# Splitting the low-half subtractions of the FFN weight chunks between VectorE and GpSimd, and moving the gate's tail behind the next pair's start

## The chip, the cores and the metric

The kernel runs on one core of one Trainium2 chip. The metric is the device time of the execution in microseconds, taken as the median of a few executions.

## What is computed

One decoder layer of a hybrid trunk is computed for 16 meta tokens, 256 prompt tokens and 8 decode tokens, all in float32. The part that the change touches is the convolutional gated FFN, with a model width of 2048 and an FFN width of 5632:

```python
def _conv_ffn(x, buf, w_up, conv_w, conv_b, w_down):
    T = x.shape[1]
    h = jnp.einsum('btd,df->btf', x, w_up)
    hp = jnp.concatenate([buf.astype(h.dtype), h], axis=1)
    c = conv_b + conv_w[0] * hp[:, 0:T]
    for i in range(1, CONV_WIDTH):
        c = c + conv_w[i] * hp[:, i:i + T]
    gate, val = jnp.split(c, 2, axis=-1)
    y = jnp.einsum('btf,fd->btd', jax.nn.silu(gate) * val, w_down)
    return y, hp[:, -(CONV_WIDTH - 1):]

def _layer(x, ...):
    ...
    x = x + _rmsnorm(jnp.einsum('btm,md->btd', mix, w_o), g_mix_post)
    f, new_conv = _conv_ffn(_rmsnorm(x, g_ffn_pre), conv_buf, w_up, conv_w, conv_b, w_down)
    x = x + _rmsnorm(f, g_ffn_post)
```

## The kernel before

Tokens lie along the free axis and features on the 128 partitions. All weights stream through the core once, in 362 chunks of up to 128 x 1024 numbers (8 blocks of 128 x 128), numbered without a gap: the indexer, the other input projections (from C_PROJ), the output projection (from C_WOP and C_WOA), the up projection (from C_UP, 176 chunks) and the down projection (from C_DOWN, 96 chunks). The matmuls run in a format of fewer mantissa bits, so each float32 factor is split into a high and a low half, and a product is three matmuls: high by high, low activation by high weight, high activation by low weight (lines 1356, 1357 and 1359). A chunk of 8 blocks is thus 24 matmuls.

A chunk passes four stages, each through a ring of RING = 4 slots. SyncE's queue loads it into raw (line 447). ScalarE rounds it into hi (hi_chunk, line 400); this waits for the load and until TensorE has used the chunk that lay four places before. Then one engine computes lo = raw - hi (lo_chunk, line 408): GpSimd (POOL) or VectorE (DVE). TensorE waits for lo in stream_tile through lo_wait, which also tells SyncE when a raw slot can be loaded again. lo_wait knows which engine made which chunk: the first 8 and all from C_PROJ to C_UP + 2 are POOL's, the rest are DVE's, counted by the semaphores lo_pool and lo_dve.

In the up stage a pair r is 4 chunks and two output tiles, v = 0 (gate) and v = 1 (value), of two chunks each; TensorE writes them to two banks in turn, and a tile may start only when the tile two before has been read out by scaled_up (line 1250). There are FT = 44 pairs. Three engines work on a pair in an order written out by hand:

- ScalarE: hi of the chunk C_UP + 4r + 4, the high half of the gated product of pair r - 1 (g_hi, line 835), hi of + 5, the bias step conv_bias of tile 0 (line 828), hi of + 6, Silu (line 849), hi of + 7, conv_bias of tile 1.
- DVE: lo of + 4, the low half g_lo of pair r - 1 (line 1274), scaled_up of tile 0 and a small copy (lines 1250 and 1253), lo of + 5, the two convolution taps (line 1261) and the addition of the decode state (line 1264) of tile 0, lo of + 6, scaled_up of tile 1, lo of + 7, the taps of tile 1, and the product of the two tiles (line 1292).
- POOL has nothing to do in the up and down stages before the final normalisation. Its last work ahead of them is lo of the first three up chunks and 16 additions to the residual (line 618).

Inside the taps each instruction waits for the one before it (st.link). act[:, 0] and act[:, 1] are one buffer each, so conv_bias of tile 0 waits on ScalarE for g_lo of the pair before.

In the down stage a tile is 6 chunks (8 or 7 blocks each), and DVE makes lo of all of them. Before that stage ScalarE issues the load of the residual, x2 (line 861), once g_hi of the last pair is done, and DVE waits for it (line 1307) before it touches any lo chunk of the stage beyond the first four.

Of the kernel before, what the change touches and what calls it, by code (L numbers as in the profile page):

```python
# [45 lines left out]
KM = D_MODEL // P  # L46
# [4 lines left out]
FT = D_FF // P  # L51
# [20 lines left out]
C_PROJ = C_IQ + 16  # L72
C_WOP = C_PROJ + 40
C_WOA = C_WOP + 16
C_UP = C_WOA + 16
# [10 lines left out]
X_PARTS = [0, 2, 4, 8, 12, 16]  # L86
KEEP = 24
EARLY = 8
UP_POOL = 3
U0, K0, V0, Q0 = 0, 8, 10, 12  # L90


# [50 lines left out]
def build_program(nc, a):  # L143
# [239 lines left out]
    def lo_wait(eng, r, cj):  # L383

        if isinstance(r, int) and 4 * r + cj < EARLY:
            eng.wait_ge(lo_pool, 4 * r + cj + 1)
        elif cj < C_PROJ:
            eng.wait_ge(lo_dve, 4 * r + cj - EARLY + 1)
        elif cj < C_UP or (isinstance(r, int) and 4 * r + cj < C_UP + UP_POOL):
            eng.wait_ge(lo_pool, 4 * r + EARLY + cj - C_PROJ + 1)  # L390
        else:
            eng.wait_ge(lo_dve, 4 * r + C_PROJ - EARLY + cj - C_UP - UP_POOL + 1)

    def hi_chunk(act_eng, r, cj, width=CW):

# [32 lines left out]
    def down_width(cj):  # L428
        i = (cj - C_DOWN) % 6
        return (DOWN_CUT[i + 1] - DOWN_CUT[i]) * P  # L430

    with nc.Block() as block:
# [7 lines left out]
        def _(sp):  # L440
# [113 lines left out]
            def load_up(r):  # L554
                for j in range(4):
                    load(r, C_UP + j, a["w_up"][2 * r + j // 2, :, (j % 2) * CW:(j % 2 + 1) * CW])

            load_up(0)
            load_up(1)
            with sp.Fori(2, FT) as i:  # L560
                load_up(i)

            def load_down(i, t):
# [17 lines left out]
        def _(pool):  # L581
# [28 lines left out]
            with pool.Fori(0, (C_UP - C_WOP - 12) // 4) as i:  # L610
                for j in range(4):
                    lo_chunk(pool, nc.gpsimd, lo_pool, i, C_WOP + 12 + j)
            for j in range(UP_POOL):
                lo_chunk(pool, nc.gpsimd, lo_pool, 0, C_UP + j)
            pool.wait_ge(x1_loaded, 64)
            for k in range(KM):
                pool.wait_ge(o_scaled, k + 1)
                nc.gpsimd.tensor_tensor(x1[:, k, L:], x1[:, k, L:], part[:, k, L:], ALU.add).then_inc(xt_ready, 1)
            pool.wait_ge(rms_ready, 4)
            for n, (k0, k1) in enumerate(Y_POOL):  # L620
                scale_rms(nc.gpsimd, k0, k1).then_inc(o_scaled_pool, 1)
# [261 lines left out]
        def _(dve):  # L883
# [329 lines left out]
            for j in range(KM):  # L1213
                dve.wait_ge(chunk_used, C_WOA + j + 1)
                nc.vector.tensor_tensor(part[:, j, L:], bank[(T_WOA + j) % 2][:, L:T], part[:, j, L:],
                                        ALU.add).then_inc(o_ready, 1)
                if j:
                    add_squares(KM + j, squares[(j - 1) % 2], L)
                if j == 10:
                    conv_state()  # L1220
            dve.wait_ge(o_ready, KM)
            add_squares(2 * KM, squares[(KM - 1) % 2], L)
            inv_rms(2, L)
# [44 lines left out]
                else:  # L1268
                    ins.then_inc(conv_ready, 1)

            def gated_low(r):

                dve.wait_ge(g_hi_ready, r + 1)
                nc.vector.tensor_tensor(g_lo[:, bass.ds(r, 1), :], act[:, 0:1, :],
                                        g_hi[:, bass.ds(r, 1), :].bitcast(F32),
                                        ALU.subtract).then_inc(g_lo_ready, 1)

            def ffn_pair(r, p, last=False, first=False):

                widths = [down_width(C_DOWN + j) if last else CW for j in range(4)]  # L1280
                lo_chunk(dve, nc.vector, lo_dve, r, C_UP + 4, widths[0])
                if not first:
                    gated_low(r - 1)
                scaled_up(r, p, 0)
                lo_chunk(dve, nc.vector, lo_dve, r, C_UP + 5, widths[1])
                conv_taps(r, 0, p)
                lo_chunk(dve, nc.vector, lo_dve, r, C_UP + 6, widths[2])
                scaled_up(r, p, 1)
                lo_chunk(dve, nc.vector, lo_dve, r, C_UP + 7, widths[3])
                conv_taps(r, 1, p)  # L1290
                dve.wait_ge(silu_ready, r + 1)
                nc.vector.tensor_tensor(act[:, 0, :], act[:, 0, :], act[:, 1, :], mul).then_inc(gate_ready, 1)

            STEPS_PER_PAIR = 7
            ffn_pair(0, 0, first=True)
# [6 lines left out]
            st.turn = 0  # L1302
            st.n = n0 + (FT - 2) * STEPS_PER_PAIR
            ffn_pair(FT - 1, 1, last=True)
            gated_low(FT - 1)
            st.link(nc.vector.memset(sumsq[:, :], 0.0))
            dve.wait_ge(x2_loaded, 16)

            def down_out(i, t, r, tail=False):
                for j in range(6):  # L1310
                    cj = C_DOWN + RING + 6 * t + j
                    if not (tail and t == 1 and j >= 2):
                        lo_chunk(dve, nc.vector, lo_dve, r, cj, down_width(cj))
                n = 2 * i + t
                dve.wait_ge(chunk_used, 4 * r + C_DOWN + 6 * (t + 1))
                nc.vector.tensor_scalar(o2[:, bass.ds(n, 1), :], bank[(T_DOWN + t) % 2][:, N_META:T].unsqueeze(1),
                                        par[:, bass.ds(G4 + n, 1)], None, mul).then_inc(o_ready, 1)
                dve.wait_ge(sq_ready, 3 * KM + n + 1)
                nc.vector.tensor_tensor(sumsq[:, N_META:], sumsq[:, N_META:], sq[:, t, N_META:], ALU.add).then_inc(sq_used, 1)
                dve.wait_ge(sq_used, 3 * KM + n)  # L1320
# [434 lines left out]
```

## Time and profile before

| what | value |
|---|---|
| median of 3 runs | 1317.09 us (1309.47 to 1318.54) |
| the profiled execution | 1309.47 us, span 1307.6 us |
| mean granted TensorE clock | 0.966 |
| TensorE busy | 1221.1 us, 93% of the span |
| DVE busy | 851.2 us, 65% |
| ScalarE busy | 557.7 us, 43% |
| POOL busy | 283.5 us, 22% |

The page gives the busy time of each engine over the whole span. The profiled execution is the fastest of the three, 7.6 us below their median, and 1.9 us of its time lie outside the span.

### The profile page before, as it was taken

Reading aid. Unit: us, or ns where it says so; the run is one execution under the profiler, and the core shown is the slowest. Engines: PE = TensorE matmul, PEld = TensorE weight load, DVE = VectorE, ACT = ScalarE, POOL = GpSimd, SP = SyncE. Lnnn points to the kernel's source line nnn. Section 1 sums busy time; section 2 is a strip of 40 time slices with the busy share of each in tenths; the row PEclk is TensorE's granted clock in tenths of the full one; section 3 lists DMA queues with packets and bytes.
Section 4 is the critical chain, followed back from the end, with each engine's and each line's share of the span. In section 5 each row is a group of like instructions: output and inputs, shape, how many; then the busy total and the mean of one; then the engine's idle time right before and its main releaser. Section 6 shows DMA issues by size and latency. Waiting matters only on the chain.

```text
span 1307.6 us, 26077 instructions
## 1 busy us (share of the span) xinstructions
PE 1221.1 (93%) x9183; PEld 1152.6 (88%) x9183; DVE 851.2 (65%) x1485; ACT 557.7 (43%) x786; POOL 283.5 (22%) x156
## 2 busy tenths in 40 slices
PE   7469997999999989999999999999999899999993
PEld 7358897986765977999999999999999899999993
DVE  7247779988810369777777777777777544444444
ACT  6123232255521447545554555455555333343331
POOL 5732576565531763000000000000000000000002
PEclk8768999999989999999999999999999999999997
DMA  8546676764564634555555555555555666666651
GB/s 278 209 129 219 201 246 208 246 214 146 178 208 148 219 114 153 190 180 176 176 174 182 176 176 176 180 178 174 173 184 173 217 180 184 181 178 178 185 148 66
DMA packets 81096, 238.66 MB, mean 183 GB/s; under 512 B 9312, under 2 KB 28992, under 8 KB 78720
## 3 DMA queue, kind: packets, MB, share of 16 engines
q1 hardware_dynamic: 75024, 225.40, 53.8%
q10 hardware_dynamic: 4832, 10.35, 2.3%
q0 software_dynamic: 1200, 2.40, 0.6%
q8 instruction: 23, 0.38, 0.1%
q14 instruction: 17, 0.14, 0.0%
HBM read 231.54 MB, written 24.16 MB: 196 GB/s over the span
## 4 chain that ended last, share of the span: by engine, by line
PE 78%; DVE 13%; issue 3%; ACT 2%; DMA 2%; another core or an unknown queue 1%; ACTq 0%; SPq 0%; DVEq 0%; POOL 0%; POOLq 0%
PE bank L1356 24%; PE bank L1357 24%; PE bank L1359 24%; PE bank L1546 2%; DVE Ws L1022 2%; DVE top8s L1021 2%; DVE mixed L1062 1%; DVE part L1228 1%; DMA raw<-in_w_in 1%; DVE k_lo L420 1%; DMA x<-xscr 1%; PE bank L1402 1%; DVE sumsq L946 1%; ACT hi L400 0%
## 5 line engine op out<-in xcount | busy, mean ns | idle before, releaser
L1356 PE MATMUL bank<-h_hi,hi 128*128 128x266 f32 (+1 forms) x2096 | 609.5, 291 | 14.6 <-DVE vT L1086 4.7
L1359 PE MATMUL bank<-h_hi,lo 128*128 128x266 f32 (+1 forms) x2096 | 606.9, 290 | 1.8 <-issue 1.8
L1357 PE MATMUL bank<-h_lo,hi 128*128 128x266 f32 (+1 forms) x2096 | 606.4, 289 | 1.0 <-issue 1.0
L400 ACT ACTIVATE hi<-raw 128x1024 fp32r<-128x1024 f32 (+2 forms) x362 | 375.3, 1039 | 527.7 <-PE bank L1359 511.2
L408 DVE TENSOR_TENSOR lo<-raw,hi 128x1024 fp32r<-128x1024 f32 (+1 forms) x279 | 332.7, 1195 | 204.6 <-ACT hi L400 165.4
L1356 PEld LDWEIGHTS bank<-h_hi,hi 128*128 128x128 f32 x2096 | 402.0, 192 | 21.5 <-POOL lo L408 9.8
L1357 PEld LDWEIGHTS bank<-h_lo,hi 128*128 128x128 f32 x2096 | 400.6, 191 | 1.2 <-issue 1.1
L1359 PEld LDWEIGHTS bank<-h_hi,lo 128*128 128x128 f32 x2096 | 400.0, 191 | 1.8 <-issue 1.8
L408 POOL TENSOR_TENSOR lo<-raw,hi 128x1024 fp32r<-128x1024 f32 (+1 forms) x83 | 202.8, 2448 | 175.5 <-ACT hi L400 175.4
L1356 PE MATMUL bank<-g_hi,hi 128*128 128x264 f32 x704 | 200.1, 284 | 4.4 <-DVE lo L408 4.4
L1357 PE MATMUL bank<-g_lo,hi 128*128 128x264 f32 x704 | 201.0, 285 | 0.0
L1359 PE MATMUL bank<-g_hi,lo 128*128 128x264 f32 x704 | 200.1, 284 | 0.0
L426 POOL TENSOR_TENSOR o<-o,rms 128x528 f32<-128x528 f32 (+1 forms) x2 | 4.4, 2202 | 786.8 <-DVE rms L941 786.8
L1356 PEld LDWEIGHTS bank<-g_hi,hi 128*128 128x128 f32 x704 | 133.3, 189 | 4.6 <-DVE lo L408 4.6
L1359 PEld LDWEIGHTS bank<-g_hi,lo 128*128 128x128 f32 x704 | 133.1, 189 | 0.0
L1357 PEld LDWEIGHTS bank<-g_lo,hi 128*128 128x128 f32 x704 | 132.7, 189 | 0.0
L1261 DVE SCALAR_TENSOR_TENSOR act<-up,par,act 128x256 f32<-128x256 f32 x176 | 84.7, 481 | 12.3 <-DVE act L1261 0.2
L1250 DVE TENSOR_TENSOR up<-bank,rms 128x266 f32<-128x266 f32 x88 | 38.2, 434 | 28.4 <-PE bank L1359 28.4
L828 ACT ACTIVATE act<-up,par 128x264 f32<-128x264 f32 x88 | 52.3, 594 | 2.1 <-DVE up L1250 2.1
L1402 PE MATMUL bank<-ikT,short 64*128 64x128 f32 (+1 forms) x64 | 15.5, 388 | 24.7 <-issue 24.4
L1021 DVE MAX8 top8s<-Ws 8x8 f32<-8x1025 f32 x31 | 37.5, 1211 | 0.4
L1022 DVE MATCH_REPLACE8 Ws<-top8s,Ws 8x1025 f32<-8x1025 f32 x31 | 37.2, 1200 | 0.0
(243 smaller groups left out, 882.6 us busy)
## 6 DMA issues: line engine op xcount, KB each, us to landing
raw<-in_w_up SPq DMA_DIRECT2D x176, 512.0 KB
raw<-in_w_in SPq DMA_DIRECT2D x56, 512.0 KB
raw<-in_w_down SPq DMA_DIRECT2D x64, 448.0 KB
raw<-in_w_o SPq DMA_DIRECT2D x32, 512.0 KB
raw<-in_w_down SPq DMA_DIRECT2D x32, 512.0 KB
kscr<-in_cache_k SPq DMA_DIRECT2D x64, 128.0 KB
vscr<-in_cache_v SPq DMA_DIRECT2D x64, 128.0 KB
mixed<-kscr SPq DMA_DIRECT2D x8, 1024.0 KB, 7.2
```

The source lines that it names most:

```text
L400: nc.scalar.activation(hi[:, s, 0:width], raw[:, s, 0:width], ACT.Copy).then_inc(hi_ready, 1)
L408: ops.tensor_tensor(lo[:, s, 0:width], raw[:, s, 0:width], hi[:, s, 0:width].bitcast(F32), ALU.subtract).then_inc(done, 1)
L828: nc.scalar.activation(act[:, v, :], up[:, p, v, CONV - 1:], ACT.Identity, scale=par[:, bass.ds(CWT + 4 * FT + f, 1)], bias=par[:, bass.ds ...
L1021: st.link(nc.vector.max(top8s[:, :], src))
L1022: st.link(nc.vector.match_replace(Ws[:, :], top8s[:, :], src, NEG))
L1250: nc.vector.tensor_tensor(up[:, p, v, :], bank[(T_UP + v) % 2][:, L:T], rms[:, L:], mul).then_inc(up_ready, 1)
L1261: st.link(nc.vector.scalar_tensor_tensor(act[:, v, 0:SEQ], up[:, p, v, i:i + SEQ], par[:, bass.ds(CWT + 2 * FT * i + f, 1)], act[:, v, 0:S ...
L1356: mm(out, w_hi, x_hi[:, k, first:], start=(opens and done == 0), stop=False)
L1357: mm(out, w_hi, x_lo[:, k, first:], start=False, stop=False)
L1359: last = mm(out, w_lo, x_hi[:, k, first:], start=False, stop=(closes and done == total))
L1402: last = mm(o, iq[:, 2 * p + e, q0:q0 + nq], ikT[:, 0:nk], start=True, stop=True)
L1546: last = mm(o, probsT[:, n, cols], v_slot(b)[:, n, :], start=False, stop=(n == PAGES - 1))
```

## The change

Even-numbered lo chunks of the up and down stages go to POOL, odd-numbered ones stay on DVE. The chunk C_UP + 1 goes from POOL to DVE, into the loop over the output projection's tiles. On DVE the taps of tile 1, the product and g_lo of a pair move to the start of the next pair (the new function gated), and the taps of tile 0 come ahead of lo of + 5. POOL gets two loops that follow its additions to the residual: two chunks for each pair, then the even chunks of the down stage. lo_wait counts accordingly. ScalarE's and TensorE's own orders stay as they are, and SyncE's loop over the pairs starts one pair earlier with the same waits.

```diff
--- before.py
+++ after.py
@@ -86,7 +86,6 @@
 X_PARTS = [0, 2, 4, 8, 12, 16]
 KEEP = 24
 EARLY = 8
-UP_POOL = 3
 U0, K0, V0, Q0 = 0, 8, 10, 12
 
 
@@ -386,10 +385,12 @@
             eng.wait_ge(lo_pool, 4 * r + cj + 1)
         elif cj < C_PROJ:
             eng.wait_ge(lo_dve, 4 * r + cj - EARLY + 1)
-        elif cj < C_UP or (isinstance(r, int) and 4 * r + cj < C_UP + UP_POOL):
+        elif cj < C_UP:
             eng.wait_ge(lo_pool, 4 * r + EARLY + cj - C_PROJ + 1)
+        elif (cj - C_UP) % 2 == 0:
+            eng.wait_ge(lo_pool, 2 * r + EARLY + C_UP - C_PROJ + (cj - C_UP) // 2 + 1)
         else:
-            eng.wait_ge(lo_dve, 4 * r + C_PROJ - EARLY + cj - C_UP - UP_POOL + 1)
+            eng.wait_ge(lo_dve, 2 * r + C_PROJ - EARLY + (cj - C_UP + 1) // 2)
 
     def hi_chunk(act_eng, r, cj, width=CW):
 
@@ -556,8 +557,7 @@
                     load(r, C_UP + j, a["w_up"][2 * r + j // 2, :, (j % 2) * CW:(j % 2 + 1) * CW])
 
             load_up(0)
-            load_up(1)
-            with sp.Fori(2, FT) as i:
+            with sp.Fori(1, FT) as i:
                 load_up(i)
 
             def load_down(i, t):
@@ -610,12 +610,18 @@
             with pool.Fori(0, (C_UP - C_WOP - 12) // 4) as i:
                 for j in range(4):
                     lo_chunk(pool, nc.gpsimd, lo_pool, i, C_WOP + 12 + j)
-            for j in range(UP_POOL):
+            for j in (0, 2):
                 lo_chunk(pool, nc.gpsimd, lo_pool, 0, C_UP + j)
             pool.wait_ge(x1_loaded, 64)
             for k in range(KM):
                 pool.wait_ge(o_scaled, k + 1)
                 nc.gpsimd.tensor_tensor(x1[:, k, L:], x1[:, k, L:], part[:, k, L:], ALU.add).then_inc(xt_ready, 1)
+            with pool.Fori(1, FT) as i:
+                for j in (0, 2):
+                    lo_chunk(pool, nc.gpsimd, lo_pool, i, C_UP + j)
+            with pool.Fori(0, KM // 2) as i:
+                for j in range(0, 12, 2):
+                    lo_chunk(pool, nc.gpsimd, lo_pool, 3 * i, C_DOWN + j, down_width(C_DOWN + j))
             pool.wait_ge(rms_ready, 4)
             for n, (k0, k1) in enumerate(Y_POOL):
                 scale_rms(nc.gpsimd, k0, k1).then_inc(o_scaled_pool, 1)
@@ -1218,6 +1224,8 @@
                     add_squares(KM + j, squares[(j - 1) % 2], L)
                 if j == 10:
                     conv_state()
+                if j == 13:
+                    lo_chunk(dve, nc.vector, lo_dve, 0, C_UP + 1)
             dve.wait_ge(o_ready, KM)
             add_squares(2 * KM, squares[(KM - 1) % 2], L)
             inv_rms(2, L)
@@ -1268,8 +1276,11 @@
                 else:
                     ins.then_inc(conv_ready, 1)
 
-            def gated_low(r):
-
+            def gated(r, p):
+
+                conv_taps(r, 1, p)
+                dve.wait_ge(silu_ready, r + 1)
+                nc.vector.tensor_tensor(act[:, 0, :], act[:, 0, :], act[:, 1, :], mul).then_inc(gate_ready, 1)
                 dve.wait_ge(g_hi_ready, r + 1)
                 nc.vector.tensor_tensor(g_lo[:, bass.ds(r, 1), :], act[:, 0:1, :],
                                         g_hi[:, bass.ds(r, 1), :].bitcast(F32),
@@ -1278,18 +1289,13 @@
             def ffn_pair(r, p, last=False, first=False):
 
                 widths = [down_width(C_DOWN + j) if last else CW for j in range(4)]
-                lo_chunk(dve, nc.vector, lo_dve, r, C_UP + 4, widths[0])
                 if not first:
-                    gated_low(r - 1)
+                    gated(r - 1, 1 - p)
                 scaled_up(r, p, 0)
+                conv_taps(r, 0, p)
                 lo_chunk(dve, nc.vector, lo_dve, r, C_UP + 5, widths[1])
-                conv_taps(r, 0, p)
-                lo_chunk(dve, nc.vector, lo_dve, r, C_UP + 6, widths[2])
                 scaled_up(r, p, 1)
                 lo_chunk(dve, nc.vector, lo_dve, r, C_UP + 7, widths[3])
-                conv_taps(r, 1, p)
-                dve.wait_ge(silu_ready, r + 1)
-                nc.vector.tensor_tensor(act[:, 0, :], act[:, 0, :], act[:, 1, :], mul).then_inc(gate_ready, 1)
 
             STEPS_PER_PAIR = 7
             ffn_pair(0, 0, first=True)
@@ -1302,14 +1308,14 @@
             st.turn = 0
             st.n = n0 + (FT - 2) * STEPS_PER_PAIR
             ffn_pair(FT - 1, 1, last=True)
-            gated_low(FT - 1)
+            gated(FT - 1, 1)
             st.link(nc.vector.memset(sumsq[:, :], 0.0))
             dve.wait_ge(x2_loaded, 16)
 
             def down_out(i, t, r, tail=False):
-                for j in range(6):
+                for j in (1, 3, 5):
                     cj = C_DOWN + RING + 6 * t + j
-                    if not (tail and t == 1 and j >= 2):
+                    if not (tail and t == 1 and j >= 3):
                         lo_chunk(dve, nc.vector, lo_dve, r, cj, down_width(cj))
                 n = 2 * i + t
                 dve.wait_ge(chunk_used, 4 * r + C_DOWN + 6 * (t + 1))
```

## Rows read from the trace of the kernel before

**Rows 1.** The page: busy time of the engines; two of its costliest groups.
```profile
PE 1221.1 (93%) x9183; PEld 1152.6 (88%) x9183; DVE 851.2 (65%) x1485; ACT 557.7 (43%) x786; POOL 283.5 (22%) x156
...
L408 DVE TENSOR_TENSOR lo<-raw,hi 128x1024 fp32r<-128x1024 f32 (+1 forms) x279 | 332.7, 1195 | 204.6 <-ACT hi L400 165.4
...
L408 POOL TENSOR_TENSOR lo<-raw,hi 128x1024 fp32r<-128x1024 f32 (+1 forms) x83 | 202.8, 2448 | 175.5 <-ACT hi L400 175.4
```

**Rows 2.** Windows: stretch, its length, busy of each engine, clock, DMA share, GB/s.
```profile
510.00:540.00 30.00, 30.00 (x246) 30.00 (x244) 26.10 (x48) 18.40 (x25) 0.00 (x0) 1.00 0.74 243
540.00:1020.00 480.00, 480.00 (x3886) 480.00 (x3885) 361.38 (x649) 241.81 (x324) 0.00 (x0) 1.00 0.54 177
1020.00:1045.00 25.00, 20.64 (x160) 20.42 (x159) 11.21 (x18) 8.11 (x10) 0.00 (x0) 0.93 0.72 235
1045.00:1285.00 240.00, 240.00 (x1979) 240.00 (x1978) 111.31 (x117) 91.32 (x102) 0.00 (x0) 1.00 0.58 169
```

**Rows 3.** Waits from 540 to 1020 us: total, times, longest.
```profile
ACT hi L400 <- PE bank L1359: 225.9, 162, 1.6
...
DVE lo L408 <- issue: 4.2, 20, 0.3
```

**Rows 4.** Timeline of DVE, one pair of the up stage: start, duration, operation.
```profile
703.97 1.23 DVE L408 TENSOR_TENSOR lo<-raw,hi 128x1024 fp32r<-128x1024 f32 x1 [0.34 <-ACT hi L400]
705.11 1.11 DVE L1261 SCALAR_TENSOR_TENSOR act<-up,par,act 128x256 f32<-128x256 f32 x2
706.36 0.17 DVE L1264 TENSOR_TENSOR act<-act,cst 128x8 f32<-128x8 f32 x1
706.65 0.43 DVE L1292 TENSOR_TENSOR act<-act 128x264 f32<-128x264 f32 x1
707.29 1.22 DVE L408 TENSOR_TENSOR lo<-raw,hi 128x1024 fp32r<-128x1024 f32 x1 [0.21 <-issue]
708.43 0.42 DVE L1274 TENSOR_TENSOR g_lo<-act,g_hi 128x264 f32 x1
708.81 0.43 DVE L1250 TENSOR_TENSOR up<-bank,rms 128x266 f32<-128x266 f32 x1
709.38 0.17 DVE L1253 COPY uplast<-up 128x10 f32 x1
709.90 1.23 DVE L408 TENSOR_TENSOR lo<-raw,hi 128x1024 fp32r<-128x1024 f32 x1 [0.34 <-ACT hi L400]
```

**Rows 5.** Timeline of ScalarE in the same pair.
```profile
705.84 1.06 ACT L400 ACTIVATE hi<-raw 128x1024 fp32r<-128x1024 f32 x1 [1.41 <-PE bank L1359]
707.21 0.43 ACT L835 ACTIVATE g_hi<-act 128x264 f32 x1 [0.31 <-DVE act L1292]
...
709.77 0.59 ACT L828 ACTIVATE act<-up,par 128x264 f32<-128x264 f32 x1
```

**Rows 6.** Timeline of DVE, three operations beside a POOL operation, earlier stages.
```profile
223.32 2.25 DVE L1068 TENSOR_TENSOR mixed<-mixed,con 128x32 f32<-128x32 f32 x1
...
296.52 0.43 DVE L1141 TENSOR_TENSOR h_lo<-bank,h_hi 128x258 fp32r<-128x258 f32 x1 [0.73 <-ACT h_hi L763]
...
349.05 3.35 DVE L420 TENSOR_TENSOR k_lo<-mixed,k_hi 128x1024 fp32r<-128x1024 f32 x1
```

**Rows 7.** Timeline of POOL over the same moments.
```profile
223.04 2.49 POOL L408 TENSOR_TENSOR lo<-raw,hi 128x1024 fp32r<-128x1024 f32 x1 [0.35 <-ACT hi L400]
...
295.90 2.40 POOL L408 TENSOR_TENSOR lo<-raw,hi 128x1024 fp32r<-128x1024 f32 x1 [2.84 <-ACT hi L400]
...
348.94 2.38 POOL L420 TENSOR_TENSOR k_lo<-mixed,k_hi 128x1024 fp32r<-128x1024 f32 x1 [3.84 <-ACT k_hi L738]
351.28 3.38 POOL L408 TENSOR_TENSOR lo<-raw,hi 128x1024 fp32r<-128x1024 f32 x1
```

**Rows 8.** Timeline of DVE where the down stage begins.
```profile
1037.38 4.36 DVE L408 TENSOR_TENSOR lo<-raw,hi 128x896 fp32r<-128x896 f32 x4 [9.16 <-DMA x<-xscr]
```

**Rows 9.** Timeline of TensorE at the same place.
```profile
1038.52 0.59 PE L1356 MATMUL bank<-g_hi,hi 128*128 128x264 f32 x1 [4.36 <-DVE lo L408]
```

## The prediction

> **What bounds the kernel now.** I read the page first. TensorE is busy for 93% of the span, DVE for 65%, POOL for 22% [rows 1]. That is an average, so the windows come next. In the body of the up stage TensorE is busy for all 480 of 480 us at a granted clock of 1.00, while DVE works 361 us and POOL none; in the down stage TensorE again fills 240 of 240 us [rows 2]. The waits of the up stage agree: ScalarE's hi chunks wait 225.9 us in 162 waits, all for TensorE to use up a slot [rows 3], and TensorE itself has no wait there. So TensorE sets the pace: 162 chunks in 480 us [rows 3] are 2.96 us for a chunk, and four of them, a pair, 11.85 us (480 / 162 x 4). Outside the two bodies one wait stands out: where the down stage begins, TensorE stands 4.36 us [rows 9], because DVE's first lo chunk there waited 9.16 us for the load of x2 [rows 8].
>
> Two readings follow. Relieving DVE can't speed up a stage in which TensorE never waits. And what the change can take away is DVE's spare time of 25% (361 of 480 us), if it makes DVE slower rather than freer.
>
> **The change, part by part.** *The lo chunks.* POOL had 83 of 362 and DVE 279 [rows 1]. By the new loops POOL gets 83 - 1 + 43 x 2 + 8 x 6 = 216, DVE the other 146. A chunk costs DVE 1.14 us from start to next start (703.97 to 705.11) [rows 4] and POOL 2.40 us [rows 7]. Taken alone that is harmless: POOL has two chunks in 11.85 us and is 4.8 us busy.
>
> *The two engines side by side.* Rows from earlier stages show what the up stage of before can't, as POOL was idle there. A DVE subtraction of 128x1024, which takes 1.23 us alone [rows 4], took 3.35 us when it was asked for 0.11 us behind a POOL chunk that took 2.38 us: 2.12 us more. A DVE operation on only 32 columns took 2.25 us beside a POOL chunk, where 8 columns alone take 0.17 us [rows 4, 6, 7]. And the next POOL chunk, begun at 351.28 while that DVE subtraction was still running, took 3.38 instead of 2.40 us [rows 7]. So the two take turns, one whole operation after the other, when both inputs of DVE's operation lie in SBUF. Where one input comes from a PSUM bank, nothing is lost: 0.43 us beside a POOL chunk (296.52) [rows 6, 7], as the same kind takes alone [rows 4]. In the up stage scaled_up (line 1250) is of this free kind; lo, the taps, the state addition, the product and g_lo all have two SBUF inputs. So a POOL chunk that gets in ahead of one of them costs DVE 2.1 us.
>
> The Trainium skill says the same more strictly: the page SBUF — State Buffer (Terms, and the section on SBUF's two separate sides) calls the port pair of DVE and GpSimd an exclusive lock that is held for the full instruction. By that rule a POOL chunk would cost DVE all of its 2.40 us, and the sum below would be 8.7 + 4.8 = 13.5 us for a pair, some 71 us over 43 pairs. The rows show 2.12 us, as some of POOL's duration lies outside the exclusion; the sum goes by the rows.
>
> *DVE's chain for a pair in the new order*, each step from its start to the next start in [rows 4, 5]:
> - taps of tile 1 of the pair before, 1.25 (705.11 to 706.36); state addition 0.29; product 0.43, hand-over to ScalarE 0.13, g_hi 0.43, hand-over back about 0.05 (my estimate from the gap of 0.05 us or less between dependent steps): 1.04; g_lo 0.38. Together 2.96.
> - scaled_up of tile 0 is 0.43, conv_bias on ScalarE 0.59, two hand-overs 0.10: 1.12. Before, lo of + 5 filled this wait; now the taps follow at once and DVE waits.
> - taps of tile 0, 1.25, state addition 0.22, lo of + 5, 1.14: 2.61.
> - scaled_up of tile 1, 0.57 (708.81 to 709.38), copy 0.17, lo of + 7, 1.14: 1.88.
> - the loop's turn, 0.21 us every second pair [rows 3]: 0.10.
>
> That is 8.67 us, below TensorE's 11.85, with 3.2 us to spare. Two POOL chunks at 2.12 us each would make it 12.91. A part hides in the gaps of 0.15 us between linked operations, so I take 2.05 us: 8.67 + 4.10 = 12.77 us. The chain is then 0.92 us longer than TensorE's pair, and it closes on itself: ScalarE takes hi of + 6 right behind conv_bias of tile 0, so POOL asks for its chunk about 0.59 + 1.06 us and a hand-over (0.1 to 0.2 us, an estimate), 1.8 us in all, behind the start of conv_bias, just while DVE is in the taps, which start 0.64 and end 1.9 us behind it. The other chunk, + 4, comes in the taps or at the product of tile 1. Each time a link of the taps lets POOL in, and the rest of the taps, Silu, the product, g_hi and hi of + 5 (behind g_hi on ScalarE) are late by 2 us. Late next is lo of + 5, which TensorE needs first: TensorE will stand in line 1356 waiting for DVE's lo. Over 43 pairs: 0.92 x 43 = 39.6 us.
>
> Why it doesn't stay at TensorE's pace: with hi of + 4 at 705.84, its end at 706.90 and that hand-over, POOL would ask between 707.0 and 707.1; the product runs from 706.65 to 707.08 [rows 4, 5]. At TensorE's pace POOL would come just at the product's end. If the product is later by a few tenths (the loop's turn alone is 0.21), POOL gets in ahead of it, and once the chain is late it can't catch up, as 12.77 is more than 11.85. The stage also starts late: from 510 to 540 us DVE is 87% busy [rows 2].
>
> *The other edits.* C_UP + 1 on DVE in the output projection's loop costs 1.14 us in a stage where DVE mostly waits for TensorE; I cost it at nothing, at most 1.2 us if uncovered. SyncE's loop has the same waits, so 0. Its loads for + 4 and + 6 are released by POOL's end, about 1.2 us later than by DVE's, with DMA 54% busy [rows 2] and a slot's turn of four chunks: 0, and about 1 us once at the start if a load isn't covered. In the down stage POOL needs 3 x 2.1 us of a tile's 16 (6 of 96 chunks in 240 us are 15 to 16 us), and DVE 3.3 us: 0.
>
> *The x2 wait.* POOL doesn't wait for x2, so the first chunk behind it (the fifth of the stage) is there in time, and TensorE first stands at the sixth, 2.6 us later (a chunk of 7 blocks, 7/8 of 2.96). Against that, g_hi of the last pair, which releases the load, comes up to 2 us later behind a POOL chunk. Between a gain of 2.6 and nothing I take 1.5 us.
>
> Sum: 39.6 - 1.5 = +38.1 us. On the profiled execution's own time that is 1309.5 + 38.1 = 1347.6; on the median of the runs shown, 7.6 us above it, 1317.1 + 38.1 = 1355. I predict 1355.
>
> **The rivals.** *No loss (not slower).* POOL's chunks fall where DVE waits anyway: the round trip through g_hi (1.04 - 0.43 = 0.6 us) and the wait for conv_bias (0.7 us). If 0.9 us or more of the 4.1 us hides, the chain is at most 11.85 us and TensorE keeps its pace; the time is 1317.1 - 2.6 to 1317.1, say 1315. For it: the margin is 0.9 of 12.8 us, and at TensorE's pace the rhythm closes too if the product always comes first. Against it: a miss of tenths loses it for good. *Half a loss.* One of the chunks hides 0.6 us: 12.2 us for a pair, 0.35 x 43 = 15 us, less the 1.5: 1331. *A larger loss.* Each chunk costs its full 2.40 us, 13.5 us for a pair: +71 us, less the 1.5: 1386; or TensorE's clock falls to its lower level in the many short stands. The windows at the start of the down stage show 0.93 granted around a stand of 4.4 us [rows 2, 9]; the stands I expect are below 1 us, 43 of them, and a lower clock would partly hide under the chain. *Faster.* Nothing but the 4.36 us wait can be won: 1312, within 1%.
>
> **How the numbers follow.** Main case (1340 to 1375) 0.70; larger loss (1375 to 1390) 0.10; half a loss (1325 to 1340) 0.07; no loss 0.12; faster by over 1% 0.01. The range 1331 to 1380 leaves out no loss, what lies beyond, and half of the larger loss: about 0.2. A measurement of this kernel can tell about 1% (13 us) from no change. Slower by over 1% holds the first three but a little: 0.86; within 1%, no loss and that little: 0.13; faster: 0.01.
>
> **What would show it.** Right: TensorE waits some 40 times in line 1356 for DVE's lo, 0.6 to 0.9 us each, in a stage of 43 x 12.8 us; line 1264's mean rises from 0.17 us to about 1 us or line 1261's from 0.48 likewise; POOL's lo has 216 instructions, its mean above 2.45 us; the down stage stays at 240 us with no wait; the granted clock stays at 1.00. Wrong: TensorE still 100% busy from 540 to 1020 us would mean that POOL's chunks hide; DVE durations unchanged beside POOL would mean that the exclusion isn't one; a stage longer than 13.2 us a pair, or a clock below 0.97 in it, would mean the larger loss.

## The result, and the profile after

| | before | changed |
|---|---|---|
| median | 1314.32 us, 4 runs (1309.47 to 1318.54) | 1348.94 us, 4 runs (1346.17 to 1350.75) |
| the same kernel in a later comparison | 1310.52 us, 21 runs | 1347.42 us, 4 runs (1346.73 to 1351.18) |

The change makes the kernel slower: 1.029 of the time before, 95% interval 1.0253 to 1.0327, in the first comparison (+34.6 us), and 1.0279 (1.0235 to 1.0324) in the later one (+36.9 us).

The rows of the changed kernel come from the profiled execution of that later comparison, which took 1347.0 us with a span of 1345.2 us. The first one, with a span of 1313.1 us, lacks a slow stretch near 40 to 75 us: TensorE runs 226 matmuls there, 62 in the later profile and 54 in that of before. The timed runs of the first comparison have spans of 1344.3 to 1348.9 us, so they fit the later profile and not this one. The up stage of the two, from the first scaled_up to the last, is the same within 0.1 us (556.5 us).

The page, to be read beside [rows 1]:

```profile
PE 1230.4 (91%) x9183; PEld 1152.7 (86%) x9183; DVE 865.4 (64%) x1352; ACT 553.3 (41%) x786; POOL 595.5 (44%) x289
...
L409 POOL TENSOR_TENSOR lo<-raw,hi 128x1024 fp32r<-128x1024 f32 (+2 forms) x216 | 515.0, 2386 | 671.9 <-ACT hi L401 667.2
L1362 PE MATMUL bank<-h_hi,hi 128*128 128x266 f32 (+1 forms) x2096 | 612.6, 292 | 44.9 <-DVE lo L409 29.7
...
L409 DVE TENSOR_TENSOR lo<-raw,hi 128x1024 fp32r<-128x1024 f32 (+1 forms) x146 | 173.8, 1194 | 201.5 <-ACT hi L401 165.0
L1269 DVE SCALAR_TENSOR_TENSOR act<-up,par,act 128x256 f32<-128x256 f32 x176 | 175.9, 1000 | 41.0 <-ACT act L834 28.6
...
L1272 DVE TENSOR_TENSOR act<-act,cst 128x8 f32<-128x8 f32 x88 | 97.0, 1103 | 12.5 <-DVE act L1269 3.4
```

DVE makes 133 chunks fewer (279 before, 146 now), which are 159 us of work less, and yet is busy for 14 us more. The time has gone into the small operations: the state addition on 8 columns, 0.17 us by itself [rows 4], has a mean of 1.10 us, and a single instruction of the taps one of 1.00 us, where a linked pair of them took 1.11 us together [rows 4].

The windows over the start, the body of the up stage and the down stage, beside [rows 2]:

```profile
510.00:540.00 30.00, 26.96 (x214) 26.31 (x213) 24.96 (x33) 13.55 (x19) 11.36 (x5) 1.00 0.51 167
540.00:1050.00 510.00, 484.06 (x3831) 475.60 (x3832) 414.85 (x559) 233.68 (x319) 192.95 (x80) 1.00 0.51 165
1080.00:1320.00 240.00, 240.00 (x1970) 240.00 (x1970) 62.76 (x74) 91.42 (x102) 96.84 (x44) 1.00 0.59 174
```

A pair is 96 matmuls, so 3831 of them in 510 us are 12.78 us for a pair, against 11.86 before (3886 in 480 us). TensorE's clock is granted in full all the same. The down stage keeps its pace: 1970 matmuls in 240 us, 1979 before.

The waits from 540 to 1050 us, beside [rows 3] (total, times, longest):

```profile
POOL lo L409 <- ACT hi L401: 314.4, 79, 4.6
ACT g_hi L841 <- DVE act L1283: 153.4, 40, 3.8
ACT act L855 <- DVE act L1272: 104.0, 39, 2.7
PEld bank L1362 <- DVE lo L409: 35.9, 40, 1.5
DVE g_lo L1285 <- ACT g_hi L841: 28.6, 40, 0.7
PE bank L1362 <- DVE lo L409: 27.2, 40, 1.3
```

ScalarE's hi no longer waits for TensorE (225.9 us before). ScalarE now waits for DVE, at the product and at the state addition, and TensorE waits once in a pair for DVE's lo: 0.68 us in its matmuls, 0.90 us in its weight loads, which start first. The second is about what a pair has become longer.

DVE in one pair of the body, beside [rows 4], and POOL in the same pair:

```profile
701.89 1.11 DVE L1269 SCALAR_TENSOR_TENSOR act<-up,par,act 128x256 f32<-128x256 f32 x2 [0.62 <-ACT act L834]
703.14 2.13 DVE L1272 TENSOR_TENSOR act<-act,cst 128x8 f32<-128x8 f32 x1
705.19 1.21 DVE L409 TENSOR_TENSOR lo<-raw,hi 128x1024 fp32r<-128x1024 f32 x1
706.33 0.42 DVE L1258 TENSOR_TENSOR up<-bank,rms 128x266 f32<-128x266 f32 x1
...
707.07 1.22 DVE L409 TENSOR_TENSOR lo<-raw,hi 128x1024 fp32r<-128x1024 f32 x1
708.21 3.12 DVE L1269 SCALAR_TENSOR_TENSOR act<-up,par,act 128x256 f32<-128x256 f32 x2
711.47 0.17 DVE L1272 TENSOR_TENSOR act<-act,cst 128x8 f32<-128x8 f32 x1
711.76 0.43 DVE L1283 TENSOR_TENSOR act<-act 128x264 f32<-128x264 f32 x1
712.91 0.43 DVE L1285 TENSOR_TENSOR g_lo<-act,g_hi 128x264 f32 x1 [0.71 <-ACT g_hi L841]
...
714.71 1.12 DVE L1269 SCALAR_TENSOR_TENSOR act<-up,par,act 128x256 f32<-128x256 f32 x2 [0.70 <-ACT act L834]
```

```profile
702.84 2.40 POOL L409 TENSOR_TENSOR lo<-raw,hi 128x1024 fp32r<-128x1024 f32 x1 [4.56 <-ACT hi L401]
708.65 2.40 POOL L409 TENSOR_TENSOR lo<-raw,hi 128x1024 fp32r<-128x1024 f32 x1 [3.41 <-ACT hi L401]
```

The pair is 12.82 us long (701.89 to 714.71). Two operations of it are stretched, each beside one of POOL's chunks. The state addition of tile 0 takes 2.13 us instead of 0.17: the chunk got in at 702.84, just ahead of it. The taps of tile 1 take 3.12 us instead of 1.11: the chunk of 708.65 got in between the two linked instructions. POOL's own operations keep their 2.40 us. Everything behind on DVE is late: lo of + 5 at 705.19, for which TensorE stands, and the product, for which ScalarE waits 3.8 us (153.4 us in 40 waits).

Where the time went, by stages. The boundaries are DVE's last operation of the output's scaling, TensorE's first matmul of the down stage and DVE's last sum of squares; first before, then the changed kernel:

```profile
502.77 0.99 DVE L1228 SCALAR_TENSOR_TENSOR part<-part,par,rms 128x266 f32<-128x266 f32 x1
...
1023.07 0.28 PE L1356 MATMUL bank<-g_hi,hi 128*128 128x264 f32 x1
...
1286.53 0.43 DVE L1319 TENSOR_TENSOR sumsq<-sumsq,sq 128x264 f32<-128x264 f32 x1 [0.46 <-ACT sq L873]
```

```profile
498.96 0.98 DVE L1236 SCALAR_TENSOR_TENSOR part<-part,par,rms 128x266 f32<-128x266 f32 x1
...
1061.03 0.28 PE L1362 MATMUL bank<-g_hi,hi 128*128 128x264 f32 x1
...
1324.07 0.43 DVE L1325 TENSOR_TENSOR sumsq<-sumsq,sq 128x264 f32<-128x264 f32 x1 [0.46 <-ACT sq L879]
```

| stretch | before | changed | difference |
|---|---|---|---|
| ahead of the first boundary | 502.8 | 499.0 | -3.8 |
| up stage | 520.3 | 562.1 | +41.8 |
| down stage | 263.5 | 263.0 | -0.4 |
| the rest | 21.1 | 21.1 | 0 |
| span | 1307.6 | 1345.2 | +37.6 |

### The profile page after: what moved, and what is told of

Its sections match the earlier page's. It is cut to its first block, busy times and chain, and to the rows that moved or that the text cites. A ratio compares the mean times of both kernels' runs of the same rounds, so it can differ in the third digit from the quotient of the medians.

```text
span 1313.1 us, 26224 instructions
## 1 busy us (share of the span) xinstructions
PE 1225.9 (93%) x9183; PEld 1148.9 (87%) x9183; DVE 865.1 (66%) x1352; ACT 552.8 (42%) x786; POOL 596.7 (45%) x289
## 4 chain that ended last, share of the span: by engine, by line
PE 41%; DVE 34%; issue 13%; ACT 6%; DVEq 3%; DMA 1%; ACTq 1%; POOL 0%; SPq 0%; POOLq 0%
DVE act L1269 14%; PE bank L1362 12%; PE bank L1363 11%; PE bank L1365 11%; DVE lo L409 5%; DVE up L1258 3%; PE bank L1552 2%; ACT act L834 2%; DVE act L1283 1%; ACT g_hi L841 1%; PE bank L1408 1%; DVE part L1236 1%; DVE k_lo L421 1%; DVE act L1272 1%; DVE mixed L1068 1%
## 5 line engine op out<-in xcount | busy, mean ns | idle before, releaser
L409 POOL TENSOR_TENSOR lo<-raw,hi 128x1024 fp32r<-128x1024 f32 (+2 forms) x216 | 514.6, 2385 | 637.8 <-ACT hi L401 628.3
L409 DVE TENSOR_TENSOR lo<-raw,hi 128x1024 fp32r<-128x1024 f32 (+1 forms) x146 | 173.6, 1192 | 178.0 <-ACT hi L401 165.0
L1269 DVE SCALAR_TENSOR_TENSOR act<-up,par,act 128x256 f32<-128x256 f32 x176 | 175.9, 1000 | 40.9 <-ACT act L834 28.6
L1272 DVE TENSOR_TENSOR act<-act,cst 128x8 f32<-128x8 f32 x88 | 97.0, 1102 | 12.5 <-DVE act L1269 3.4
L841 ACT ACTIVATE g_hi<-act 128x264 f32 (+1 forms) x44 | 18.7, 425 | 166.8 <-DVE act L1283 166.8
L855 ACT ACTIVATE act<-act 128x264 f32<-128x264 f32 x44 | 18.7, 424 | 117.1 <-DVE act L1272 117.1
L1285 DVE TENSOR_TENSOR g_lo<-act,g_hi 128x264 f32 (+1 forms) x44 | 19.1, 434 | 31.0 <-ACT g_hi L841 31.0
```

Source lines behind the costliest of these rows:

```text
L409: ops.tensor_tensor(lo[:, s, 0:width], raw[:, s, 0:width], hi[:, s, 0:width].bitcast(F32), ALU.subtract).then_inc(done, 1)
L841: nc.scalar.activation(g_hi[:, bass.ds(r, 1), :], act[:, 0:1, :], ACT.Copy).then_inc(g_hi_ready, 1)
L1269: st.link(nc.vector.scalar_tensor_tensor(act[:, v, 0:SEQ], up[:, p, v, i:i + SEQ], par[:, bass.ds(CWT + 2 * FT * i + f, 1)], act[:, v, 0:S ...
L1272: ins = nc.vector.tensor_tensor(act[:, v:v + 1, SEQ:], act[:, v:v + 1, SEQ:], cst[:, 0, bass.ds(f, 1), :], ALU.add)
```

## The experiments

**Is it the order or the split?** The first kernel takes DVE's new order alone and leaves all chunks of the up stage beyond the first three on DVE; the second is the changed kernel with DVE's old order.

In order_only the function gated is that of the change, and the pair becomes:

```diff
                 if not first:
-                    gated_low(r - 1)
+                    gated(r - 1, 1 - p)
                 scaled_up(r, p, 0)
-                lo_chunk(dve, nc.vector, lo_dve, r, C_UP + 5, widths[1])
                 conv_taps(r, 0, p)
+                lo_chunk(dve, nc.vector, lo_dve, r, C_UP + 5, widths[1])
                 lo_chunk(dve, nc.vector, lo_dve, r, C_UP + 6, widths[2])
                 scaled_up(r, p, 1)
                 lo_chunk(dve, nc.vector, lo_dve, r, C_UP + 7, widths[3])
-                conv_taps(r, 1, p)
-                dve.wait_ge(silu_ready, r + 1)
-                nc.vector.tensor_tensor(act[:, 0, :], act[:, 0, :], act[:, 1, :], mul).then_inc(gate_ready, 1)
```

> The new order of the gate's tail on DVE, with every lo chunk of the FFN on DVE as before (POOL idle there). Turn-taking theory: the chain of a pair is 8.67 + 2 x 1.14 = 10.95 us, below TensorE's 11.85, so the time is that of before, within 5 us. Rival 'the order itself lengthens the chain': a loss of 15 us or more, with TensorE waiting for DVE's lo some 40 times.

Measured: 1310.9 us, 0.9995 (0.9964 to 1.0027). The window of the up stage:

```profile
540.00:1020.00 480.00, 480.00 (x3885) 480.00 (x3884) 361.65 (x650) 245.36 (x325) 0.00 (x0) 1.00 0.54 178
```

TensorE is busy for all 480 us again. The new order by itself costs nothing.

And split_only, against the changed kernel:

```diff
                 if not first:
-                    gated(r - 1, 1 - p)
+                    gated_low(r - 1)
                 scaled_up(r, p, 0)
-                conv_taps(r, 0, p)
                 lo_chunk(dve, nc.vector, lo_dve, r, C_UP + 5, widths[1])
+                conv_taps(r, 0, p)
                 scaled_up(r, p, 1)
                 lo_chunk(dve, nc.vector, lo_dve, r, C_UP + 7, widths[3])
+                conv_taps(r, 1, p)
+                dve.wait_ge(silu_ready, r + 1)
+                nc.vector.tensor_tensor(act[:, 0, :], act[:, 0, :], act[:, 1, :], mul).then_inc(gate_ready, 1)
```

> The split of the lo chunks between POOL and DVE as in the changed kernel, with DVE's old order of the gate. Turn-taking theory: the chain is 8.67 less about 0.7 (lo of + 5 fills the wait for conv_bias again) plus 4.1 = 12.1 to 12.8 us, so a loss of 10 to 40 us over before. Rival 'the order is the cause': the time of before.

Measured: 1360.66 us, 1.0372 (1.0322 to 1.0422), 48.8 us above the kernel before, more than the changed kernel and more than the 10 to 40 us that were expected. So the split alone brings the whole loss, and the new order gives some 11 us of it back (0.008 of 1312). A pair takes 12.93 us (3564 matmuls in 480 us). The expectation had the chain 0.7 us shorter in this order; the timeline shows DVE waiting 0.75 us for ScalarE's hi ahead of its second lo instead, as both chunks of POOL now fall into taps and Silu is late. The waits of TensorE from 540 to 1020 us name another releaser:

```profile
PE bank L1362 <- DVE up L1258: 30.8, 38, 0.9
```

In the old order it is not lo but scaled_up, which frees the bank, that comes too late behind the stretched taps.

**Is it POOL's reading beside DVE, or the place of the chunks?** The next two kernels keep every chunk where it was before, all on DVE. POOL only does work that nobody waits for, on a buffer of its own that nothing else uses, released by hi of + 4 and + 6 as in the changed kernel. In the first it is a subtraction of 128x1024 numbers. The computed output is not touched by it.

This is dummy_read:

```diff
+            nc.gpsimd.memset(spare[:, :], 0.0).then_inc(spared, 1)
+            with pool.Fori(1, FT) as i:
+                for j in (0, 2):
+                    pool.wait_ge(hi_ready, 4 * i + C_UP + j + 1)
+                    pool.wait_ge(spared, 2 * i + j // 2 - 1)
+                    nc.gpsimd.tensor_tensor(spare[:, :], spare[:, :], spare[:, :], ALU.subtract).then_inc(spared, 1)
```

> The kernel before, and two subtractions of 128x1024 on a spare SBUF buffer for each pair on POOL, paced like the lo chunks of the changed kernel; nobody waits for them and no lo chunk moves. Turn-taking theory: DVE's chain with all four lo chunks is about 8.67 - 0.7 + 2.3 = 10.3 us, with two POOL operations in it 14 us, so a loss of 70 to 100 us, more than the change's. Rival 'POOL's lo is late for TensorE or releases the load late': no loss, as nothing depends on this work.

Measured: 1356.41 us, 1.035 (1.0297 to 1.0402). Nobody waits for this work, and it costs 44.5 us. The window, then DVE beside it, and POOL:

```profile
540.00:1020.00 480.00, 453.55 (x3594) 445.71 (x3593) 437.92 (x599) 219.58 (x299) 142.21 (x75) 1.00 0.50 164
```

```profile
805.94 2.53 DVE L1269 SCALAR_TENSOR_TENSOR act<-up,par,act 128x256 f32<-128x256 f32 x2
```

```profile
806.30 1.90 POOL L626 TENSOR_TENSOR spare<-spare 128x1024 f32<-128x1024 f32 x1 [5.09 <-ACT hi L402]
```

The taps grow by 1.42 us (2.53 less 1.11) beside an operation of 1.90 us. That is less than a lo chunk costs, as this subtraction takes 1.90 us and not 2.40. It differs from lo in three ways: it has one buffer as both inputs, writes in place and writes plain float32; which of them makes it shorter wasn't varied. The expected 70 to 100 us were too high: they took 14 us for a pair with two operations at the price of lo, and measured are 12.82 us (3594 matmuls in 480 us). Two at 1.42 us leave 9.98 us for the chain without POOL, where the expectation had 10.3.

The second, dummy_write, has POOL write the same buffer without reading it, three fills in place of each subtraction:

```diff
+                    for _ in range(3):
+                        pool.wait_ge(spared, n)
+                        nc.gpsimd.memset(spare[:, :], 0.0).then_inc(spared, 1)
+                        n += 1
```

> As the run before, but POOL fills the spare buffer with three constant writes of 128x1024 (0.96 us each in the trace of before) in place of each subtraction. If the two engines exclude each other only where POOL reads SBUF: no loss, within 5 us. If any POOL access excludes DVE: a loss of 50 us or more.

Measured: 1312.03 us, 1.0011 (0.9987 to 1.0036). The window, then DVE's operations beside POOL's three fills:

```profile
540.00:1020.00 480.00, 480.00 (x3885) 480.00 (x3884) 388.18 (x647) 241.35 (x325) 226.21 (x238) 1.00 0.53 177
```

```profile
810.40 1.23 DVE L410 TENSOR_TENSOR lo<-raw,hi 128x1024 fp32r<-128x1024 f32 x1
811.54 0.43 DVE L1285 TENSOR_TENSOR g_lo<-act,g_hi 128x264 f32 x1
...
812.76 0.57 DVE L1264 COPY uplast<-up 128x10 f32 x1
```

```profile
810.34 2.97 POOL L628 MEMSET spare<- 128x1024 f32 x3 [2.96 <-ACT hi L402]
```

POOL is busy for 226 us here, more than with its two lo chunks (193 us in 510), and nothing is lost. Both inputs of lo and of g_lo lie in SBUF, and beside a fill they take 1.23 and 0.43 us, as they do alone [rows 4], where the subtraction of the same size took 3.35 us beside a subtraction of POOL [rows 6, 7]. So it isn't POOL's being busy that costs, but its reading SBUF. A POOL operation that reads one input only wasn't tried. Only the copy, which has one input, is held up by a fill: 0.57 us for 0.17 [rows 4]; DVE's busy time rises by 27 us, and its slack covers that. The Trainium skill, page SBUF — State Buffer, in the section on SBUF's two separate sides, draws the line at this place: a DVE operation with two SBUF inputs contends "only against a GpSimd op that reads SBUF", one in a 2-port mode with any. The traces agree: lo and g_lo keep their 1.23 and 0.43 us beside fills, and the taps take 2.53 us for 1.11 beside a subtraction. The taps themselves never fell beside a fill in this window, so that they would keep their time there is not shown.

**Does one chunk cost less?** Two kernels leave one chunk of a pair on POOL, + 4 or + 6, in the new order, and make all chunks of the down stage on DVE.

POOL's loop in pool_one4 (in pool_one6 it is (2,)):

```diff
             with pool.Fori(1, FT) as i:
-                for j in (0, 2):
+                for j in (0,):
                     lo_chunk(pool, nc.gpsimd, lo_pool, i, C_UP + j)
```

> The changed kernel with only the chunk + 4 of each pair on POOL; + 6 and the down stage's chunks go back to DVE. Turn-taking theory: the chain is 8.67 + 1.14 + 2.05 = 11.86 us, as long as TensorE's pair: the time of before, at most 8 us above. If the loss goes with the moved bytes or the number of POOL chunks alone: half of the change's loss, 15 to 20 us.

> The same with only the chunk + 6 of each pair on POOL, + 4 on DVE. Its POOL chunk is asked for right behind conv_bias of tile 0 and so always falls into the taps. Turn-taking theory: 8.67 + 1.14 + 2.05 plus up to 0.4 us of waiting for hi: 11.86 to 12.2 us a pair, a loss of 0 to 16 us.

Measured: 1321.4 us, 1.0069 (1.004 to 1.0098), and 1330.13 us, 1.0133 (1.0093 to 1.0173). The windows of the two, in this order:

```profile
540.00:1020.00 480.00, 480.00 (x3834) 475.67 (x3834) 386.17 (x599) 235.09 (x320) 94.70 (x40) 1.00 0.54 174
```

```profile
540.00:1020.00 480.00, 477.27 (x3784) 469.24 (x3783) 378.36 (x592) 231.72 (x316) 93.86 (x39) 1.00 0.51 172
```

A pair takes 12.02 us (3834 matmuls) and 12.18 us (3784). The prediction's chain gives 8.67 us for a pair without the two even chunks, 1.14 us more for each of them that DVE makes and 2.05 us more for each that POOL makes: 10.95 with none on POOL, 11.86 with one, 12.77 with two. Measured are 11.86 (TensorE's pace, as 10.95 lies below it), 12.02 or 12.18, and 12.78 us. One chunk already brings the chain to TensorE's 11.85 us, with nothing to spare. In pool_one4 the trace shows no wait of TensorE, whose busy share of 480 of 480 us hides that 52 matmuls fewer ran than before, but DVE's own pair there is 12.01 us long:

```profile
806.69 0.43 DVE L1284 TENSOR_TENSOR act<-act 128x264 f32<-128x264 f32 x1
807.84 0.43 DVE L1286 TENSOR_TENSOR g_lo<-act,g_hi 128x264 f32 x1 [0.71 <-ACT g_hi L842]
808.19 0.43 DVE L1259 TENSOR_TENSOR up<-bank,rms 128x266 f32<-128x266 f32 x1
...
809.56 1.11 DVE L1270 SCALAR_TENSOR_TENSOR act<-up,par,act 128x256 f32<-128x256 f32 x2 [0.62 <-ACT act L835]
...
819.85 0.43 DVE L1286 TENSOR_TENSOR g_lo<-act,g_hi 128x264 f32 x1 [0.71 <-ACT g_hi L842]
```

Two round trips in it are longer than the prediction had them: from the product to g_lo 1.15 us for 1.04 (806.69 to 807.84), and from scaled_up to the taps 1.37 for 1.12 (808.19 to 809.56). In pool_one6 DVE also waits 0.3 us for ScalarE's hi ahead of its last lo. Both losses lie a little beyond what was expected: 9 us (5 to 13) for at most 8, and 17 us (12 to 23) for at most 16.

**The down stage and the x2 wait.** down_only splits the chunks of the down stage alone; x2_late leaves all chunks as before and only moves DVE's wait for x2 from the start of the down stage to behind its last inv_rms, where x2 is first needed (POOL gets the same wait at its own first use).

```diff
             st.link(nc.vector.memset(sumsq[:, :], 0.0))
-            dve.wait_ge(x2_loaded, 16)
...
             inv_rms(4, N_META)
+            dve.wait_ge(x2_loaded, 16)
```

> The kernel before with only the down stage's even lo chunks on POOL. Theory: the wait for x2 moves from the fifth to the sixth chunk, a gain of 1 to 3 us and no new wait in the stage; the up stage as before. Rival: the split costs something in the down stage too.

> The kernel before with DVE's wait for x2 moved from ahead of the down stage's lo chunks to behind the last normalisation factor, where x2 is first read (POOL waits there too). Theory: TensorE's stand of 4.4 us and the slow clock behind it go: a gain of 4.4 to 6 us, 0.3 to 0.5%, faster than both kernels. Rival: the fifth chunk then waits for something else (its load or its hi) and the gain is below 2 us.

> The kernel before with DVE's wait for x2 moved behind the last inv_rms, once more, as the measure of the next run. Theory A (its gain of 4.4 us in the first call was TensorE's stand of 4.36 us at the start of the down stage): ratio 0.994 to 0.999, a gain of 2 to 5 us, and no stand of TensorE for DVE's lo at that place. Theory B (the gain was chance): ratio above 0.999.

Measured: down_only 1308.77 us, 0.9994 (0.9966 to 1.0022), where TensorE still stands 2.7 us for DVE's lo behind x2; the expected gain of 1 to 3 us is neither shown nor excluded. x2_late 1305.37 us, 0.9966 (0.9943 to 0.9989), and once more 1301.52 us, 0.9933 (0.9905 to 0.9962). The start of the down stage in its profile, to be read beside the third row of [rows 2]:

```profile
1020.00:1045.00 25.00, 25.00 (x208) 25.00 (x207) 13.40 (x19) 10.55 (x13) 0.00 (x0) 1.00 0.80 267
```

TensorE's stand is gone (25.00 of 25 us busy, 208 matmuls where 160 ran), and so is the lower clock behind it (1.00, not 0.93). At TensorE's pace of 0.12 us a matmul, 48 matmuls are 5.8 us, of which the stand itself is 4.36. The profiles agree: from the first matmul of the down stage to the end it is 278.7 us (1019.64 to 1298.3) where before it was 284.5 (1023.07 to 1307.6), 5.9 us less. The gain of 9 us in the second run, where 2 to 5 were expected, is thus more than the edit explains: that profile also reaches the end of the output's scaling 3.4 us sooner, in code that the edit leaves alone. The intervals of the two runs overlap. This is the fastest kernel of the study but for the next, which is level with it.

**The same exclusion in an earlier stage.** In the kernel before, three DVE operations of 704 columns (conv_state) run in a row behind tile 10 of the output projection, beside POOL's chunks, and TensorE stands 2.54 us at 467.54 for DVE to read out its bank. spread_x2_late is x2_late with these three behind tiles 6, 8 and 10.

```diff
-                if j == 10:
-                    conv_state()
+                if j in (6, 8, 10):
+                    conv_state((j - 6) // 2)
```

> The same as x2_late_again, and besides conv_state's three DVE operations of 704 columns, all at j = 10 of the output projection's loop in the kernel before, are spread over j = 6, 8 and 10. In the trace of before they take 0.90, 2.99 and 2.94 us there, the last two beside POOL's lo chunks, and TensorE stands 2.54 us at 467.54 for want of DVE's read-out. Theory A (the same exclusion between DVE and POOL as in the change, small enough here to be got round by the order): the stand goes, 2.5 to 4 us less than x2_late_again, some 1302 us. Theory B (the stand comes from the loads or from TensorE's own order): as x2_late_again within 1 us, and a stand of about the same length stays near there.

Measured: 1302.21 us, 0.9927 (0.9901 to 0.9953), level with x2_late_again. The window of that place, first before, then spread:

```profile
461.00:481.00 20.00, 15.83 (x113) 15.33 (x112) 10.41 (x14) 7.61 (x11) 12.34 (x5) 0.91 0.44 148
```

```profile
461.00:481.00 20.00, 18.38 (x151) 18.09 (x151) 8.84 (x18) 10.35 (x14) 12.65 (x5) 1.00 0.47 159
```

The stand went, and 151 matmuls ran there where 113 did. The stretch from the first k_lo (282.38 us; 279.12 in x2_late_again) to the last operation of the output's scaling is 216.5 us for 220.2, 3.8 us shorter in the profile. Yet that kernel came to the first k_lo 3.3 us later, so that both spans are alike (1297.8 and 1298.3). The expected 2.5 to 4 us are there in the stage and not in the time. Why the part ahead, whose code is the same, is longer stays open.

**The changed kernel once more.**

> The changed kernel once more, unaltered. Its first profiled execution lacks two waits of 16 us near 40 to 73 us that the profile of before has, so that the two can be compared only by stage: 517.5 to 561.7 us in the up stage and 262.8 to 259.9 us behind it, +41.3 us in all, where the timed runs gave +34.6. Theory A (the early waits come and go between executions, and the rest of the difference lies in stages that the change doesn't touch): ratio 1.025 to 1.033 as before, an up stage of 558 to 564 us with 40 or so waits of TensorE for DVE's lo, and the missing 7 us are found ahead of the up stage. Theory B (the rhythm of the up stage itself differs from one execution to the next): this profile's up stage is 553 to 557 us long, or its pair shorter than 12.8 us.

Measured: 1347.42 us, 1.0279 (1.0235 to 1.0324). The up stage is as long as in the first profile, so its rhythm doesn't vary. The missing microseconds lie ahead of it. One place is a stretch of 20 us, the same work in both, first before, then changed:

```profile
361.94:381.94 20.00, 20.00 (x114) 15.26 (x113) 4.97 (x16) 5.65 (x11) 8.38 (x4) 0.83 0.57 186
```

```profile
362.75:382.75 20.00, 20.00 (x127) 13.71 (x125) 5.07 (x16) 5.66 (x11) 8.41 (x4) 1.00 0.72 227
```

TensorE was granted 0.83 of its clock in the one and all of it in the other. From the first k_lo (281.94 and 282.75) to the end of the output's scaling, the changed kernel needs 4.6 us less (216.2 for 220.8), though its first edit, C_UP + 1 in the output projection's loop, comes near the end of that stretch. The change is not the cause: the first profile of the same changed kernel needs 220.0 us for this stretch (246.92 to 466.91), and pool_one4 216.1 us. These two short ones, of changed_again and pool_one4, are the ones with a granted clock of 1.00 in every window of 20 us of the stretch, though the stand of 2.54 us at tile 10 is in them too (465.29 in changed_again). In the other profiled executions of the study with the slow stretch near 40 us the first boundary lies anywhere from 497.5 to 508.1 us. So the -3.8 us are a difference between executions.

## Why the prediction was right

The forecast was +38.1 us; the timed runs gave +34.6 and +36.9, the profiles +37.6. The forecast of 1355 us in all lies 6 us above the 1348.9 measured, 3 of them because it stood on the median of three runs, 1317.1, which a fourth brought to 1314.3. The mechanism is right and most of its terms are; that the spans come so close to the sum is in part luck, as the start of the up stage cost 2 us more than forecast and the stages ahead of it happened to take 3.8 us less.

- *TensorE sets the pace, so relieving DVE gains nothing.* TensorE is busy for 480 of 480 us before and still is, with the same 3885 matmuls, in order_only and in dummy_write, where DVE works 27 us more. No run relieves DVE without putting work on POOL that reads SBUF.
- *The two engines take turns where DVE reads twice from SBUF and POOL reads.* Right, and shown by the pair of dummy kernels: two subtractions a pair that nobody needs cost 44.5 us, fills cost nothing. scaled_up, whose one input is a bank, stays at 0.42 us. The prediction had spoken of two-input operations only; the copy of line 1261 with one input is also held, 0.57 us beside a fill and 1.78 us in the row of the stage's start, where it was asked for behind a POOL chunk (507.65, below). No step hung on it, as in the body it never fell beside POOL.
- *A chunk on POOL costs DVE 2.05 us, the chain is 12.77 us for a pair.* Measured: 2.13 less 0.17 is 1.96, and 3.12 less 1.11 is 2.01 us; the pair 12.78 in the mean. Each of the two was 0.04 to 0.09 us cheaper than forecast. Against that two round trips were forecast too short: from the product to g_lo 1.15 us (711.76 to 712.91) for 1.04, and from scaled_up to the taps about 1.4 us for 1.12. The errors nearly cancel, so that the 12.77 is a little luckier than its parts. The rival of the full 2.40 us a chunk (13.5 us for a pair, 1386) is excluded by these rows.
- *Where the chunks fall.* As forecast: + 6 comes in at the end of the taps of tile 0, ahead of their state addition, and + 4 within the taps of tile 1.
- *The up stage, +39.6 us.* +41.8: 43 x 0.92 is the body (12.78 less 11.86), and 2.2 us more remain, for which the sum had no term. Most of them lie at its start: from 510 to 540 us 214 matmuls ran where 246 did before; 32 of them are 3.9 us, and 2.5 pairs at 0.92 us account for only 2.3. POOL makes two chunks in a row there (first row), and DVE's copy and taps stand beside them:

```profile
506.77 4.99 POOL L409 TENSOR_TENSOR lo<-raw,hi 128x1024 fp32r<-128x1024 f32 x2 [5.79 <-ACT hi L401]
```

```profile
507.65 1.78 DVE L1261 COPY uplast<-up 128x10 f32<-128x10 f32 x1
509.35 3.21 DVE L1269 SCALAR_TENSOR_TENSOR act<-up,par,act 128x256 f32<-128x256 f32 x2
```

- *The x2 wait, -1.5 us.* Mis-sized: the stand is 0.8 us shorter, and the down stage 0.4 us. Counted from the first matmul of the down stage, TensorE's stand begins 2.6 us later than before, as forecast, but the load of x2 is issued 2.0 us later (1066.98 less 1061.03 is 5.95, before 1027.04 less 1023.07 is 3.97). The prediction had named both ends, 2.6 and nothing, and its 1.5 was too near the first. The stand is 3.60 us now, 4.36 before:

```profile
1078.30 0.39 PE L1362 MATMUL bank<-g_hi,hi 128*128 128x264 f32 x1 [3.60 <-DVE lo L409]
```

- *The mean of POOL's lo above 2.45 us.* Missed: 2.386, less than the 2.448 of before. A part of that is that 32 of the 216 chunks have 896 columns, in the down stage, and take 2.12 us; those of 1024 columns have a mean of 2.44, and 2.47 before. But in the up stage they took 2.42. POOL nearly always came first and DVE did the waiting; the prediction's 3.38 us row was of a POOL operation that came second.
- *The other edits at nothing.* The down stage's pace and the clock are as forecast. The part ahead of the up stage came out 3.8 us shorter; the forecast had 0 for it, and the first profile of the changed kernel shows that it isn't the change's. This is what brings the sum of +41.8 and -0.4 down to the +37.6 of the spans.
- *The rival without loss* needed 0.9 us to hide. pool_one4 shows how thin that was: with one chunk, at an expected 11.86 us, some 9 us were already lost.

## What to carry to other kernels

An idle engine isn't free when it shares something with the busy one: here a chunk moved from DVE to POOL took 1.14 us from DVE and put about 2.0 us of standing still on it. Before splitting elementwise work between the two, look in the trace for a DVE operation with SBUF inputs that ran beside a POOL operation, take the stretch of it as the price, and compare that with what the moved piece cost where it was. And in a kernel that TensorE bounds, look for the few places where TensorE does stand: moving one wait to where its data is used gave 5 to 9 us in the time, of which the profiles show 5.9 in its stage.

## What the runs showed of the hardware

- POOL filling SBUF (226 us in 480) doesn't hold those of DVE's operations with two SBUF inputs that fell beside it: lo keeps 1.23 us, g_lo and the product 0.43. Only a copy went from 0.17 to 0.57 us.
- A POOL subtraction of 128x1024 takes 2.40 us from two buffers into a third (the kernel's lo) and 1.90 us with one buffer as both inputs and output. DVE's operation beside it is stretched by about 0.4 to 0.5 us less than that in both cases (1.96 to 2.01, and 1.42).
- Windows of 20 to 25 us around a stand of TensorE have a granted clock of 0.91 (a stand of 2.54 us, in the kernel before) or 0.93 (4.36 us before, 3.60 us in the changed kernel, from 1070 to 1095 us). But the same stand of 2.54 us left it at 1.00 in changed_again (460 to 480 us), so the length of a stand alone doesn't settle it. Forty stands of 0.7 to 0.9 us, one in every 12.8 us, left it at 1.00.
